# Two block-diagonal recurrence gates as four 64 by 64 products on quarters of the array

## The diff under test

`wax` keeps the blocks of both gates in the four quarters of one 128 by 128 weight matrix: those of `w_x` on the diagonal, those of `w_a` off it. Each gate is two 64 by 64 products. The products of `w_a` land on the other half of the partitions than their features, and ScalarE reads each half from there and writes it to its own place, with two sigmoids of 64 partitions in place of one of 128. GpSimd's fill with zeros is gone.

```diff
--- before.py
+++ after.py
@@ -195,7 +195,7 @@
         o_lo = low_place("o_lo", [P, KC, T])
         qT = sb("qT", [P, KC, T], scope=s1)
         s1a = ExitStack()
-        wax = sb("wax", [P, 2, KC, P], scope=s1a)
+        wax = sb("wax", [P, KC, P], scope=s1a)
         s1a.close()
         S = sb("S", [P, 2, 2, 3 * P], scope=s1)
         PTa = sb("PTa", [P, 2, 2, 3 * P], scope=s1)
@@ -286,7 +286,6 @@
         dense_in = [sem(f"dense_in{s}") for s in range(RING)]
         w13_in = [sem(f"w13_in{e}") for e in range(QUAD)]
         w2_in = [sem(f"w2_in{e}") for e in range(QUAD)]
-        wax_zero = sem("wax_zero")
         wax_in = sem("wax_in")
         z_ready = [sem(f"z_ready{b}") for b in range(2)]
         z_free = [sem(f"z_free{b}") for b in range(2)]
@@ -504,13 +503,11 @@
                 for b in range(2):
                     pool.wait_ge(z_free[b], Z_FIRST + L * Z_HALF)
                 carry_wait(pool)
-                nc.gpsimd.memset(wax[:, :, :, :], 0.0).then_inc(wax_zero, 1)
-                pool.wait_ge(wax_zero, L + 1)
-                carry_wait(pool)
                 for j, w in enumerate(("w_x", "w_a")):
                     src = inp[w][bass.ds(L, 1)].rearrange("l (c g) i o -> g i (l c) o", g=2)
                     for g in range(2):
-                        pool.dma_start(wax[g * HD:g * HD + HD, j, :, g * HD:g * HD + HD], src[g]).then_inc(wax_in, 16)
+                        at = (g ^ j) * HD
+                        pool.dma_start(wax[g * HD:g * HD + HD, :, at:at + HD], src[g]).then_inc(wax_in, 16)
                 pool.wait_ge(z_free[Z_V % 2], z_count(L, Z_V) + 1)
                 carry_wait(pool)
                 rows = lambda o: o[bass.ds(L, 1)].rearrange("l b t g d -> (l b t) (g d)")
@@ -660,9 +657,12 @@
                     i = z_q(c)
                     over_parts(L, bank_of(L, i), D_Q + c // 2, c % 2 * P, x_hi, x_lo).then_inc(z_ready[i % 2], 1)
                     pe.wait_ge(u_ready, L * KC + c + 1)
+                    lru_gate = [bank_of(L, z_lru(c, j)) for j in range(2)]
                     for j in range(2):
-                        i = z_lru(c, j)
-                        mm(bank_of(L, i)[:, 0:U], wax[:, j, c, :], u_[:, c, :], start=True, stop=True).then_inc(z_ready[i % 2], 1)
+                        for g in range(2):
+                            rows, cols = slice(g * HD, g * HD + HD), slice((g ^ j) * HD, (g ^ j) * HD + HD)
+                            last = mm(lru_gate[j][cols, 0:U], wax[rows, c, cols], u_[rows, c, :], start=True, stop=True)
+                        last.then_inc(z_ready[z_lru(c, j) % 2], 1)
                 def gate_chunks(ms):
                     for m in ms:
                         if m >= KC:
@@ -1114,8 +1114,13 @@
                     for j, (dst, b) in enumerate(((gx_, V_BX), (gl_, V_BA))):
                         i = z_lru(c, j)
                         bank = z_item(L, i)
-                        activation(dst[:, c, :], bank[:, 0:U], ACT.Sigmoid, bias=prm_all[:, L, b * KC + c:b * KC + c + 1])\
-                            .then_inc(z_free[i % 2], 1)
+                        if j == 0:
+                            last = activation(dst[:, c, :], bank[:, 0:U], ACT.Sigmoid, bias=prm_all[:, L, b * KC + c:b * KC + c + 1])
+                        else:
+                            for g in range(2):
+                                x, y = slice(g * HD, g * HD + HD), slice(HD - g * HD, 2 * HD - g * HD)
+                                last = activation(dst[x, c, :], bank[y, 0:U], ACT.Sigmoid, bias=prm_all[x, L, b * KC + c:b * KC + c + 1])
+                        last.then_inc(z_free[i % 2], 1)
                     if c in (1, 3):
                         high_parts(L, 5 + c // 2)
                 def keep_gates(ms):
```

## The program it belongs to

```python
u = sum((xc[:, j:j + T] * conv_w[j] for j in range(CONV_W)), conv_b)
ub = u.reshape(B, T, RNN_BLOCKS, RNN_BW)          # 16 blocks of 64 features
gx = sigmoid(einsum('btnc,ncd->btnd', ub, w_x).reshape(B, T, D_RNN) + b_x)
ga = sigmoid(einsum('btnc,ncd->btnd', ub, w_a).reshape(B, T, D_RNN) + b_a)
log_a = -RG_C * ga * softplus(-a_param)
a = exp(log_a)
b = sqrt(-expm1(2.0 * log_a)) * gx * u
_, h = lax.associative_scan(_lin_combine, (a, b), axis=1)
```

## Baseline

| what | value |
|---|---|
| median of three runs | 1621.61 us |
| profiled execution, its span | 1618.9 us |
| TensorE busy | 1577.1 us (97%) |
| ScalarE busy | 570.5 us (35%) |
| VectorE busy | 749.1 us (46%) |
| granted TensorE clock | 0.999 of full |
| share of TensorE in the chain that ended last | 93% |
| gate matmuls (line 665) | 64 passes, 408 ns each from start to end |
| ScalarE, crosswise copy of 32x288 (line 1101) | 402 ns mean |
| ScalarE, sigmoid of 128x291 (line 1117) | 504 ns mean |
| ScalarE, high part of 128x1024 (line 1042), twice a piece | 1051 ns mean |

### Profiler output for the unedited kernel

The page is one execution under the profiler, slowest core; times in us unless marked ns, Lnnn a source line. Parts: engine busy times, 40 slices in busy tenths (PEclk is TensorE's granted clock), DMA queues, the critical chain, the costliest instruction groups (busy, mean ns, idle before and its releaser), DMA issues.

```text
span 1618.9 us, 25680 instructions
## 1 busy us (share of the span) xinstructions
PE 1577.1 (97%) x9514; PEld 1042.4 (64%) x9514; DVE 749.1 (46%) x1543; ACT 570.5 (35%) x1132; POOL 23.0 (1%) x38
## 2 busy tenths in 40 slices
PE   7999999999999999999999999999999999999997
PEld 6968997645555554555588699965555555455553
DVE  5668666234333323433574786562433332342336
ACT  4756443222232222223257664342223223222322
POOL 2000000000000000000010000000000000000000
PEclk9999999999999999999999999999999999999999
DMA  8552456499999999999436434458999999999990
GB/s 231 185 195 94 132 163 234 186 402 390 404 406 391 406 389 414 383 413 394 165 118 213 160 101 154 141 208 318 383 409 398 398 403 396 402 404 393 409 379 31
DMA packets 141556, 477.35 MB, mean 295 GB/s; under 512 B 10020, under 2 KB 74084, under 8 KB 108724
## 3 DMA queue, kind: packets, MB, share of 16 engines
q1 hardware_dynamic: 139728, 473.50, 75.8%
q0 software_dynamic: 1408, 2.85, 0.6%
q10 hardware_dynamic: 356, 0.13, 0.0%
HBM read 474.88 MB, written 1.57 MB: 294 GB/s over the span
## 4 chain that ended last, share of the span: by engine, by line
PE 93%; DVE 4%; ACT 1%; issue 1%; DMA 0%; SPq 0%; DVEq 0%; ACTq 0%
PE ps L881 27%; PE ps L901 14%; PE ps L556 7%; PE ps L569 6%; PE ps L570 6%; PE ps L571 6%; PE ps L922 4%; PE ps L863 4%; PE ps L923 4%; PE ps L864 4%; PE ps L866 2%; PE ps L910 1%; PE ps L843 1%; PE ps L889 1%; PE ps L665 1%
## 5 line engine op out<-in xcount | busy, mean ns | idle before, releaser
L881 PE MATMUL ps<-experts,xg 128*64 128x512 f32 x2048 | 450.5, 592 | 0.0
L881 PEld LDWEIGHTS ps<-experts,xg 128*64 128x64 f32 x2048 | 147.9, 137 | 290.6 <-issue 289.7
L901 PE MATMUL ps<-experts,hidT 128*64 128x512 f32 x1024 | 233.8, 598 | 1.1 <-ACT hidT L1247 1.1
L569 PE MATMUL ps<-parts 128*128 128x288 f32 x736 | 223.5, 304 | 2.4 <-DVE dense_lo L1375 2.1
L571 PE MATMUL ps<-parts,dense_lo 128*128 128x288 f32 x736 | 216.6, 294 | 0.0
L1703 DVE TENSOR_TENSOR hid<-ps,hid 128x256 f32<-128x256 f32 x64 | 27.2, 425 | 385.1 <-ACT hid L1241 385.1
L1255 ACT ACTIVATE yh<-ps,gsl 128x512 fp32r<-128x512 f32 x128 | 88.0, 687 | 230.1 <-PE ps L901 230.1
L1241 ACT ACTIVATE hid<-ps 128x256 f32<-128x256 f32 x64 | 24.6, 384 | 397.6 <-PE ps L881 397.6
L1715 DVE SCALAR_TENSOR_TENSOR yl<-ps,gsl,yh 128x512 fp32r<-128x512 f32 x128 | 96.1, 751 | 122.9 <-ACT yh L1255 122.9
L1233 ACT ACTIVATE xg<-ps,gperm_all 128x256 f32<-128x256 f32 x256 | 130.6, 561 | 61.4 <-PE ps L866 57.8
L901 PEld LDWEIGHTS ps<-experts,hidT 128*64 128x64 f32 x1024 | 68.2, 136 | 121.1 <-issue 121.1
(11 more groups left out here) (285 smaller groups left out, 2038.3 us busy)
## 6 DMA issues: line engine op xcount, KB each, us to landing
experts<-in_w SPq DMA_DIRECT2D x384, 1024.0 KB, 9.4
dense<-in_w_in SPq DMA_DIRECT2D x34, 1024.0 KB, 5.6
dense<-in_w_br_rnn SPq DMA_DIRECT2D x8, 1024.0 KB, 5.4
dense<-in_w_br_attn SPq DMA_DIRECT2D x8, 1024.0 KB, 5.1
dense<-in_w_out SPq DMA_DIRECT2D x8, 1024.0 KB, 5.2
dense<-in_ws SPq DMA_DIRECT2D x6, 1024.0 KB, 5.6
tok<-in_x_prompt SPq DMA_DIRECT2D x1, 1024.0 KB, 5.4
out_y_prompt<-tok SPq DMA_DIRECT2D x2, 512.0 KB, 2.6
```

The lines of the kernel that those rows point to most:

```text
L569: mm(bank[:, 0:T], w_hi[:, k, col:col + P], hi[:, k, :], start=k == 0, stop=False)
L881: last = mm(ps[e % 2 * CAP:(e % 2 + 1) * CAP, 2, :], xg[:, k, e * CAP:e * CAP + CAP], experts[:, e, 0:2, k * DE:k * DE + DE], start=k == 0 ...
L901: last = mm(ps[e % 2 * CAP:(e % 2 + 1) * CAP, 3 + b, :], hidT[:, m, e % 2 * CAP:(e % 2 + 1) * CAP], experts[:, e, 2, m * D + b * 512:m * D ...
```

## A guess before measuring

TensorE was taken to bound the chunk stage; of 4.3 us saved there, ScalarE's longer chunks let through 0.5 us in the first layer and 1.7 in the second, 2.2 us in all: 1619.4 us, 8 in 10 between 1615.8 and 1622.5.

## Timing with the edit

Change in run time: +0.17%.

The changed kernel took 1624.87 us (median of 13 runs, 1624.07 to 1625.78) against 1621.65 us (13 runs, 1620.36 to 1624.12) for the kernel before: a ratio of 1.0017, 95% interval 1.001 to 1.0024. It became slower by about 3 us, where 2 us less were forecast. The profiled execution ran 1625.2 us, its span is 1623.3 us, 4.4 us longer than before's.

What follows compares the result with a forecast made beforehand.

Steps and rivals of the forecast that it cites:

- ScalarE could almost hold TensorE's pace: Chunk stage, ScalarE: one more activation a chunk, 0.41 us, making about 3.1 us for 2.7, plus 2.0 us high-part copies twice a layer.
- 0.5 us saved in the first layer and 1.7 in the second: Chunk stages: first layer leaves 0.5 of TensorE's 1.9 us, ending 83.2 for 83.75; second waits for TensorE, 1.7 comes through.
- TensorE would save 0.27 us a chunk: Gate passes on TensorE: eight quarter-tile passes, 3.5 at a time, some 0.7 us for 0.98; 4.3 us in all.
- the fear that only two would: Strongest way to the other side: quarters overlap only two at a time and pay the tile change, 1.2 us a chunk, 1625 us.
- going back to the full array: TensorE behind each chunk's quarter passes: about 0.15 us, added to 0.56 us for the passes.
- the removed fill of GpSimd held up nobody: GpSimd's zero fill ahead of the gate weights' load: its removal adds nothing to the 2.2 us sum.

## Looking back

### Why the prediction was wrong

**That the change would save time because ScalarE could almost hold TensorE's pace.** The forecast gave ScalarE 3.12 us a chunk, 2.7 us as before and one more activation of 0.41 us, a price taken from a copy of 32 partitions. It took 3.36 us for 2.73, and this term failed. A sigmoid is longer, 0.50 us, and a second thing was missed: whole sigmoids follow one another every 0.40 us because they overlap, while two of 64 partitions each followed every 0.51 us. One sigmoid of 0.40 us became two of together 1.04 us. The Trainium skill, "ScalarE: Activation LUTs", section "What ACT_TABLE_LOAD costs", gives, for 128 partitions, about 280 ns plus 0.833 ns an element for an activation whose bias is an operand with one value a partition, and says that activations back to back overlap by about 93 ns. By that page 291 columns would take 522 ns, an estimate; this trace, with 0.50 us and 0.40 us from start to start, is close to both for whole sigmoids, but from one half to the next it shows no overlap.

With only the sigmoid split, straight and without any other part of the change, the first layer's stage grew by 1.03 us (32.70 us for 31.67) and the second layer's was unchanged. In the first layer ScalarE begins the second chunk 5.7 us behind TensorE's first gates, in the second layer 4.4 us (kernel before). So in the first layer six chunks of 3.36 us and 4.0 us of high-part copies end behind TensorE, and in the second there is just enough room beside full products. Beside the shorter quarter products ScalarE sets the pace in the second layer too: from the second to the last chunk it never waits for TensorE there. The forecast had 0.5 us saved in the first layer and 1.7 in the second; the changed kernel measured 1.1 us lost and 0.5 saved.

**That TensorE would save 0.27 us a chunk.** It saved 0.13. Four quarters do run at once, so the fear that only two would did not come true. The forecast had 0.56 us for the eight passes and 0.15 us for going back to the full array, 0.71 us in place of 0.98; the trace has 0.85 us. The passes held the array for 0.65 us, not 0.56, and the change of tile cost 0.20 us: 0.09 us more ahead of the first pass, and 0.11 us more behind the first full product. No row of the kernel before had shown the 0.15 us. The Trainium skill, "TensorEngine Tiling (Array Packing)", section "Key Properties", says that a change of the tiling mode drains the engine; the gap of 0.22 us in place of 0.13 ahead of the first quarter pass is in line with that. With whole sigmoids both stages came out 0.93 and 0.94 us shorter, and that is all there was to gain.

**That the removed fill of GpSimd held up nobody.** The forecast put its removal at nothing. No other engine waited for the fill, but it kept a transfer back. Without it the load of the gate weights (four transfers of 128 KB) starts 1.7 us sooner, while the third weight piece is under way. From 16 to 20 us the queue of that piece moved 0.88 MB for 1.14, and the piece landed 16.4 to 17.2 us after its issue in the four kernels with the early load, against 13.9 to 14.9 us in the four with the old one. The Trainium skill, "DMA: Bandwidth & Descriptors", section "Queues, rings and completion order", says that each engine takes packets in turn from the queues that have work; the longer landing agrees, though no run here shows the turns themselves. Where TensorE's first 32 products took 8.0 us, it now waited 3.5 to 3.9 us for what is made of that piece, for 1.8 us before, and its granted clock was 0.50 for about three microseconds behind the wait. Where they took 9.8 us, as in the profiled execution of the changed kernel, the wait was 1.75 us as before, and the later piece cost nothing. With the early load alone, all arithmetic as before, the first gates came 3.17 us later and the lowest run was 1622.05 us for 1620.40. With the fill put back into the changed kernel seven of eleven runs came below 1623 us, where it had none of 13; the ratio fell from 1.0017 (1.001 to 1.0024) to 1.0008 (0.9999 to 1.0017), two intervals that overlap.

**The main cause.** Two parts of the change cost more than the quarters save. The split sigmoid makes ScalarE the pace of the stage, so that the two stages together are 0.6 us longer instead of 1.9 us shorter, as the profile without early load and without a fall of the clock shows (1619.5 for 1618.9 us). With whole sigmoids in the changed kernel, which then leaves the halves of the second gate exchanged, all 11 runs ended below its lowest (1623.88 us at most for 1624.07 at least). The early load of the weights takes away the executions that begin quickly: none of 24 runs with it and the split sigmoid (13 of the changed kernel, 11 with TensorE kept at work through the wait) ended below 1623.6 us, where 26 of 67 before ended below 1622. Of the 5.5 us between forecast and median, 2.8 us lie in the two stages (0.6 us lost for 2.2 saved).

**What stays open.** How the other 2.7 us divide between the early load, the clock and the chance of a quick or slow start. The 13 runs of the kernel before that stand beside the changed kernel hold more quick ones than the rest; against all 67 the median is 2.1 us higher and not 3. The clock went to 0.50 behind the first layer's stage in the profiled execution (1.69 us), did not in the one with the fill put back, though TensorE waited the same 1.95 us there, and did behind the second layer's stage in the kernel with quarter products, whole sigmoids and the fill, which waited 1.70 us. Keeping TensorE at work through the wait removed the stretch in the profile and left the median where it was (1624.76 us). Nor does a median here separate small parts: with the early load alone or the split alone the ratio's interval still holds 1.

### What to carry to other kernels

A sum of durations misses overlap: read the cost of one more instruction from start to start between its like, and count an instruction that is cut in two along the partitions at twice its length until a trace shows less; here 0.40 us became 1.04. Before a fill or a wait is removed as idle, ask what it held back and which transfer is on the way at that moment. And a gain on the engine that sets the pace is worth no more than the room of the next engine in each of the stages, counted from where that one really starts.

### What the runs showed of the hardware that was not expected

Four 64 by 64 float32 products, eight passes of 291 columns, gave the array free 0.65 us after the first began, where two full-array products took 0.98 us. Two activations of 64 partitions and 291 columns follow each other every 0.51 us, straight or exchanged, while those of 128 partitions do every 0.40 us. A half on the partitions where the whole sigmoid ahead of it begins followed that one after 0.40 us as well; that the first partition decides is not shown. And TensorE's clock fell to 0.50 of its rate for some three microseconds behind waits of 1.7 to 3.9 us in some executions, and behind waits of 1.70 to 1.96 us in others it did not.
